# Norms that make u by token halves, and an up-projection whose head takes four products of the first half

## The chip, the cores and the metric

The kernel runs on one core of a Trainium2 chip. The metric is the device time of one execution in microseconds (us). The engines are TensorE (PE, matmuls; PEld, its weight loads), VectorE (DVE), ScalarE (ACT), GpSimd (POOL) and SyncE (SP, which issues DMAs). Each works through its own instructions in the order in which they are written; between engines semaphores set the order.

## The reference, cut to what matters

One inference step of a two-layer trunk on 512 prompt tokens and 32 sample tokens, 544 in all, with 1024 features in float32. Each layer has a half-step SwiGLU feed-forward part, a token-mixing part, and a second half-step feed-forward part. Each part begins with a modulated norm; the feed-forward parts go on with an up-projection.

```python
def rmsnorm(x, g):
    y = x * rsqrt(mean(x * x, axis=-1, keepdims=True) + EPS)
    return y * g

def swiglu(u, w_up, w_down):
    h = u @ w_up
    a, b = split(h, 2, axis=-1)
    return (silu(a) * b) @ w_down

u = rmsnorm(x, ng[0]) * (1.0 + sc1) + sh1
x = x + 0.5 * g1 * swiglu(u, w_ffn_up[l, 0], w_ffn_down[l, 0])
...                                     # norm 1 and the token mixing
u = rmsnorm(x, ng[2]) * (1.0 + sc3) + sh3
x = x + 0.5 * g3 * swiglu(u, w_ffn_up[l, 1], w_ffn_down[l, 1])
```

## The kernel before

Features lie on the 128 partitions, in `KT` = 8 tiles, and tokens along the free axis: `T` = 544, `HALF` = 272, of which `TP` = 512 are the prompt. The first half holds tokens 0 to 271, the second 272 to 543 (the prompt's end at 512, and the samples).

**A norm** (`norm(l, n)`, n = 0, 1, 2) needs three engines. TensorE adds the squares (`sum_squares`). ScalarE makes the roots `rs` from them by a Ln and an Exp with scale -0.5, each behind a table load. VectorE multiplies each of the eight tiles of x by `rs` into u (`un_done` counts these). ScalarE then scales each tile of u in place with its modulation factor and adds the shift, an Identity activation with two per-partition operands (`up_done` counts these). VectorE modulates the sample columns by itself (`us_done`). Norm 1, in front of the token mixing, does the Exp, the eight products and the eight scalings twice, once for each half; norms 0 and 2, in front of the two feed-forward parts, do them once over the whole width. In norm 0 the scalings also wait for `mod_ready`, the modulation factors, for which TensorE works through panels of `w_ada`.

**An up-projection** (`ffn`) goes over 22 panels (q = 0 to 21) of weights, 128 columns of a and 128 of b each. Every panel is a 2 x 2 block product (feature halves by token halves) made in seven products by Strassen's scheme (Winograd's form): M1 = first feature half by first token half, M2 = second feature half by first token half, and M6, M7, M5, M4, M3, which use sums of weights (`wsum`, made by GpSimd in `block_sums`) and sums of token blocks (`tsum`, made by VectorE, counted by `t_sums`). A product is four matmuls of 128 x 128 by 272 columns; `wi_pe` counts products, and `up_product(q, name)` gives the place of a product in the order of the first two panels, where it isn't the regular one. M1 and M2 add up in one bank, `bx` (bank 0 for even panels, 3 for odd). M1 is needed alone as well, so ScalarE copies it out to `first_out` before M2 may be added (`wi_act` counts ScalarE's work on a panel: that copy, SiLU of the first half, SiLU of the second). VectorE adds `first_out` to M6 (`second_out`), to M7 and so on (`wi_dve` counts six such steps); M7 goes into M6's bank, so it waits for the first of them. At the end of a panel VectorE multiplies the two halves of the hidden value into `hid` (stored in `proj`).

The order of TensorE's products is written out by hand. For q >= 2 it is M1, M6, M2, M7, M5, M4, M3. The head of an up-projection is other: M1 of panel 0, M1 of panel 1, M2 of panel 0, then M6, M7, M5, M4, M3 of panel 0, and after them M6, M2, M7, M5, M4, M3 of panel 1. In the first feed-forward part products of the modulation (`modulation`, with panels of `w_ada`) stand between panels, one of them between panels 0 and 1.

Weights come through a ring of four slots by SyncE's DMAs in a fixed order; GpSimd makes a panel's weight sums as soon as its panel is there and the room is free, for panel 1 after the third token sum, for panel 2 after M3 of panel 0.

There are four heads in an execution: norm 0 and norm 2 of layers 0 and 1. The middle norm (norm 1) is followed by the input projection, not by such a head.

Of the kernel before, what the change touches and what calls it, by code (L numbers as in the profile page):

```python
# [19 lines left out]
P = 128  # L20
# [4 lines left out]
T = TP + TS  # L25
# [86 lines left out]

U0 = (0, 8, 24)

# [4 lines left out]
def up_product(q, name):  # L119

    if q < 2:
        return {"M1": (1, 2), "M2": (3, 10), "M6": (4, 9), "M7": (5, 11), "M5": (6, 12), "M4": (7, 13),
                "M3": (8, 14)}[name][q]
    return 7 * q + ("M1", "M6", "M2", "M7", "M5", "M4", "M3").index(name) + 1
# [105 lines left out]
def build(nc, xT, cT, cst_d, lp_d, pages_d, w_ada, w_up, w_down, w_in, w_gate, w_branch, w_out,  # L230
          cache_d, o_y, o_k, o_v, o_conv, o_shift, o_wkv, o_pool):
    ctx = ExitStack()
    with ctx:
# [30 lines left out]
        def carve(at, *shape):  # L264
# [6 lines left out]
            if len(shape) == 4:  # L271
# [92 lines left out]
                    u[:, :, :].rearrange("p a (b n) -> p (a b) n", n=HALF),  # L364
                    y[:, :, :].rearrange("p a (b n) -> p (a b) n", n=HALF))
        turned_mod = ptmp[:, 256:512]
        gate1, gate2 = gt[:, 0, 0:HALF], gt[:, 0, HALF:T]
# [87 lines left out]
        sum_done = signal("square_sums", 3)  # L455
        rt_done = signal("roots", 4)
        un_done = signal("normed", 32)
        up_done = signal("u_prompt", 32)
        us_done = signal("u_sample", 3)
# [198 lines left out]
        def _(pe_):  # L658
# [60 lines left out]
            def ffn(l, f):  # L719
# [20 lines left out]
                for q in range(FT):  # L740
# [17 lines left out]
                    if q == 0:  # L758
                        panel(l, f"up{f}", place)
                        product(bx, w(0, 0), tok(0, 0), True, u0=0)  # L760
                        s1 = panel(l, f"up{f}", up_place(f, 1))
                        product(3, lambda k: ring[:, s1, k * 256:k * 256 + P], tok(0, 0), True)
                        pe_.wait_ge(wi_act.sem, wi_act.upto(l, 3 * unit + 1))
                        product(bx, w(4, 0), tok(4, 0), False, u0=4)
                    if q >= 2:
                        panel(l, f"up{f}", place)
                        pe_.wait_ge(wi_act.sem, wi_act.upto(l, 3 * (unit - 2) + 2))
                        product(bx, w(0, 0), tok(0, 0), True)
# [5 lines left out]
                    if f == 0 and q - 1 in CHUNK_DONE:  # L774
                        turn_modulation(l, CHUNK_DONE[q - 1])
                    if q:
                        pe_.wait_ge(wi_act.sem, wi_act.upto(l, 3 * unit + 1))
                        product(bx, w(4, 0), tok(4, 0), False)
# [589 lines left out]
        def _(act):  # L1368
# [43 lines left out]
            def norm(l, n):  # L1412
                if l == n == 0:
                    for k in range(KT):
                        if k % 4 == 0:
                            act.wait_ge(x_half_loaded[k // 4].sem, 16)
                        square(l, n, k, k)
                    act.wait_ge(const_loaded.sem, 16)
                act.wait_ge(sum_done.sem, sum_done.upto(l, n + 1))

                link(l, f(halves(rs[:, :]), ps[:, SUM_BANK[n]:SUM_BANK[n] + 2, 0:HALF], ACT.Ln, scale=1.0 / D_MODEL, bias=cst[:, BIAS:BIAS + 1]))
                for a, b in ((0, HALF), (HALF, T)) if n == 1 else ((0, T),):
                    f(rs[:, a:b], rs[:, a:b], ACT.Exp, scale=-0.5).then_inc(rt_done.sem, 1)
                if n == 0:
                    copy_modulation(l, CHUNK - 1)
                    copy_modulation(l, 2 * CHUNK - 1)
                    act.wait_ge(mod_ready.sem, mod_ready.upto(l, 1))
                for i, (a, b) in enumerate(((0, HALF), (HALF, TP)) if n == 1 else ((0, TP),)):
                    for k in range(KT):
                        act.wait_ge(un_done.sem, un_done.upto(l, U0[n] + 8 * i + k + 1))  # L1430
                        f(u[:, k, a:b], u[:, k, a:b], ACT.Identity, scale=mod_a[:, 8 * n + k, 0:1],
                          bias=mod[:, 24 * n + k, 0:1]).then_inc(up_done.sem, 1)

            def ffn(l, n):
                norm(l, 2 * n)

                for q in range(FT):
                    unit, bx = n * FT + q, 3 * (q % 2)
                    if n == 0 and q - 1 in CHUNK_DONE:
                        copy_modulation(l, CHUNK * CHUNK_DONE[q - 1] + CHUNK - 1)  # L1440
                    act.wait_ge(wi_pe.sem, wi_pe.upto(l, 7 * unit_of(f"up{n}", 0) + up_product(q, "M1")))
                    if q:
                        act.wait_ge(wi_dve.sem, wi_dve.upto(l, 6 * (unit - 1) + 4))
                    f(first_out, ps[:, bx, 0:HALF], ACT.Copy).then_inc(wi_act.sem, 1)
                    act.wait_ge(wi_pe.sem, wi_pe.upto(l, 7 * unit_of(f"up{n}", 0) + up_product(q, "M2")))
                    act.wait_ge(h_done.sem, h_done.upto(l, unit))
                    f(gate1, ps[:, bx, 0:HALF], ACT.Silu).then_inc(wi_act.sem, 1)
                    act.wait_ge(wi_dve.sem, wi_dve.upto(l, 6 * unit + 5))
                    f(gate2, c12, ACT.Silu).then_inc(wi_act.sem, 1)
                if n == 0:  # L1450
                    copy_modulation(l, 9 * CHUNK - 1)
                seven(l, 2 * n)
# [184 lines left out]
        def _(dve):  # L1637
# [27 lines left out]
            def norm(l, n):  # L1665
                if l == 0 and n == 0:
                    for k in range(1, 6):
                        add_squares(l, n, k)
                for i, (a, b) in enumerate(((0, HALF), (HALF, T)) if n == 1 else ((0, T),)):
                    dve.wait_ge(rt_done.sem, rt_done.upto(l, (1, 2, 4)[n] + i))  # L1670
                    for k in range(KT):
                        tt_(u[:, k, a:b], x[:, k, a:b], rs[:, a:b], MUL).then_inc(un_done.sem, 1)
                if n == 0:
                    keep_modulation(l, 0)
                    keep_modulation(l, 1)
                    modulation_factors(l, 2, (0,), ())
                dve.wait_ge(un_done.sem, un_done.upto(l, U0[n] + (16 if n == 1 else 8)))
                us = u[:, :, TP:T].rearrange("p k (s t) -> p k s t", s=NSEQ)
# [114 lines left out]
            def ffn(l, n):  # L1793
                norm(l, 2 * n)

                dve.wait_ge(up_done.sem, up_done.upto(l, U0[2 * n] + 4))
                dve.wait_ge(us_done.sem, us_done.upto(l, 2 * n + 1))
                b11, b12, b21, b22 = u[:, 0:4, 0:HALF], u[:, 0:4, HALF:T], u[:, 4:8, 0:HALF], u[:, 4:8, HALF:T]
                tt_(tsum[:, 0], b12, b11, SUB).then_inc(t_sums.sem, 1)
                dve.wait_ge(up_done.sem, up_done.upto(l, U0[2 * n] + 8))  # L1800
                dve.wait_ge(t_sums.sem, t_sums.upto(l, 4 * n + 1))
# [3 lines left out]
                for q in range(FT):  # L1805
# [10 lines left out]

                    scalar(1)
                    products("M6")
                    tt_(second_out, first_out, ps[:, by, 0:HALF], ADD).then_inc(wi_dve.sem, 1)
                    if q == 0:  # L1820
# [4 lines left out]
                    products("M7")  # L1825
                    tt_(third_out, first_out, ps[:, by, 0:HALF], ADD).then_inc(wi_dve.sem, 1)
                    products("M5")
                    own_done(2)
                    tt_(third_out, third_out, ps[:, bz, 0:HALF], ADD).then_inc(wi_dve.sem, 1)
                    products("M4")  # L1830
                    tt_(c21, first_out, ps[:, by, 0:HALF], ADD).then_inc(wi_dve.sem, 1)
                    products("M3")
# [631 lines left out]
```

## Time and the profile before

| what | value |
|---|---|
| time, median of 3 runs | 3265.43 us (3261.36 to 3266.7) |
| span of the profiled execution | 3264.3 us, 42565 instructions |
| mean granted TensorE clock | 0.989 of full |
| TensorE busy | 3181.2 us, 97% of the span |
| chain that ended last | PE 92%, DVE 3%, ACT 3%, DMA 1%, issue 1% |

The profiled execution has no time of its own beside its span; the span is the time from its first to its last instruction, and it lies 1.1 us under the median of the runs. A matmul of 272 columns in float32 stands as two records in the trace, so a product has eight. The granted clock is a share of 2.4 GHz: 1.00 is that, 0.50 is 1.2 GHz. `L1378` is ScalarE's helper for every activation, `L1648` VectorE's for tensor-tensor, `L660` TensorE's for matmuls, and `L629` GpSimd's weight sums; the tiles tell which step it is (`ws` holds `rs`, `first_out` and the other sums; `y` holds `tsum`).

### The profile page before, as it was taken

How to read it: one execution, taken by the hardware profiler on the slowest of the kernel's cores; microseconds unless marked ns; L12 is line 12 of the kernel's file. 1: busy time of each engine (PE TensorE's matmuls, PEld its weight loads, DVE VectorE, ACT ScalarE, POOL GpSimd, SP SyncE). 2: the span in 40 equal slices, each digit the busy share in tenths (PEclk: the TensorE clock that was granted, in tenths of full speed). 3: DMA queues.
4: the chain of work that ended last, by engine and by line, in shares of the span. 5: the costliest groups of instructions: out<-in, count | busy, mean ns of one | idle time of the engine just before them, and what ended most of it. 6: DMA issues, size and time to landing. Idle time of an engine off the chain costs nothing.

```text
span 3264.3 us, 42565 instructions
## 1 busy us (share of the span) xinstructions
PE 3181.2 (97%) x17648; PEld 2514.6 (77%) x17648; DVE 1156.8 (35%) x2169; ACT 469.7 (14%) x844; POOL 856.3 (26%) x741
## 2 busy tenths in 40 slices
PE   7999999999999999999989999999999999999998
PEld 4777887677777778888867778876777777788787
DVE  3222322353232463344232223324433234633432
ACT  2000002413110120000020000034021111200000
POOL 2333330210000234344333333311100003343442
PEclk9999999999999999999999999999999999999999
DMA  6444323431111222222254443233311103222221
GB/s 262 181 161 175 113 81 104 142 120 43 45 50 49 83 77 91 78 79 83 85 220 173 157 174 106 88 111 116 120 49 50 49 33 108 74 81 78 78 81 63
DMA packets 72288, 335.32 MB, mean 103 GB/s; under 512 B 10401, under 2 KB 27553, under 8 KB 38945
## 3 DMA queue, kind: packets, MB, share of 16 engines
q1 hardware_dynamic: 63360, 312.03, 26.4%
q0 software_dynamic: 6176, 16.79, 1.7%
q10 hardware_dynamic: 2560, 3.80, 0.3%
q8 instruction: 140, 2.29, 0.3%
q14 instruction: 52, 0.42, 0.0%
HBM read 326.55 MB, written 6.02 MB: 102 GB/s over the span
## 4 chain that ended last, share of the span: by engine, by line
PE 92%; DVE 3%; ACT 3%; DMA 1%; issue 1%; SPq 0%; DVEq 0%; ACTq 0%
PE ps L660 91%; ACT ws L1378 1%; DVE ws L1648 1%; ACT L1378 1%; DVE proj L1648 1%; DMA lp<-params 0%; DMA ring<-w_up 0%; DVE ws L1651 0%; DMA ring<-w_ada 0%; DVE y L1648 0%; DVE x L1651 0%; ACT proj L1378 0%; DVE masked_room L1994 0%; PE ps L715 0%; ACT u L1378 0%
## 5 line engine op out<-in xcount | busy, mean ns | idle before, releaser
L660 PE MATMUL ps<-u,ring 128*128 128x272 f32 x4608 | 1160.1, 402 | 31.4 <-ACT u L1378 19.7
L660 PEld LDWEIGHTS ps<-u,ring 128*128 128x128 f32 x4608 | 869.8, 193 | 252.5 <-issue 57.3
L1648 DVE TENSOR_TENSOR ws<-ws,ps 128x272 f32<-128x272 f32 (+2 forms) x778 | 346.7, 451 | 1518.6 <-PE ps L660 1509.1
L629 POOL TENSOR_TENSOR masked_room<-ring 128x512 f32<-128x512 f32 (+1 forms) x76 | 96.0, 1263 | 1363.3 <-DVE pause L2320 694.4
L660 PE MATMUL ps<-y,ring 128*128 128x272 f32 x1376 | 352.9, 394 | 2.9 <-DVE proj L1648 2.9
L1378 ACT ACTIVATE ws<-ps 128x272 f32<-128x272 f32 (+1 forms) x398 | 155.1, 396 | 1354.0 <-PE ps L660 1353.7
L660 PE MATMUL ps<-y,masked_room 128*128 128x272 f32 x1296 | 316.0, 393 | 6.7 <-DVE ws L1648 6.7
L660 PE MATMUL ps<-y,ws 128*128 128x272 f32 x1296 | 315.9, 393 | 1.2 <-DVE ws L1648 1.2
L660 PEld LDWEIGHTS ps<-y,ring 128*128 128x128 f32 x1376 | 262.3, 191 | 58.6 <-DVE proj L1648 4.4
L660 PEld LDWEIGHTS ps<-y,masked_room 128*128 128x128 f32 x1296 | 245.4, 190 | 60.3 <-issue 9.9
L660 PEld LDWEIGHTS ps<-y,ws 128*128 128x128 f32 x1296 | 245.7, 190 | 54.2 <-issue 4.0
L629 POOL TENSOR_TENSOR ws<-ring 128x512 f32<-128x512 f32 (+1 forms) x76 | 94.3, 1241 | 620.0 <-PE ps L660 346.2
L1378 ACT ACTIVATE ws<-ws 128x272 f32<-128x272 f32 (+4 forms) x170 | 107.2, 634 | 828.9 <-DVE ws L1648 775.1
L660 PE MATMUL ps<-proj,ring 128*128 128x272 f32 x832 | 200.5, 393 | 1.4 <-DVE proj L1648 1.4
L660 PEld LDWEIGHTS ps<-proj,ring 128*128 128x128 f32 x832 | 157.7, 190 | 35.4 <-DVE proj L1648 2.3
L660 PE MATMUL ps<-ws 64*64 64x64 f32 (+6 forms) x2656 | 173.6, 265 | 2.4 <-DVE ws L2025 2.1
L617 POOL DMA_DIRECT2D ws<-cache x128 | 68.8, 537 | 384.7 <-PE ps L660 324.1
L660 PEld LDWEIGHTS ps<-ws 64*64 64x64 f32 (+5 forms) x2656 | 124.2, 138 | 53.7 <-issue 36.4
L1648 DVE TENSOR_TENSOR proj<-ws 128x272 f32<-128x272 f32 x176 | 162.2, 941 | 6.2
L660 PE MATMUL ps<-u,ws 128*128 128x272 f32 x576 | 142.4, 392 | 0.0
L660 PE MATMUL ps<-u,masked_room 128*128 128x272 f32 x576 | 142.4, 392 | 0.0
L660 PEld LDWEIGHTS ps<-u,ws 128*128 128x128 f32 x576 | 109.4, 190 | 22.6
(195 smaller groups left out, 2613.2 us busy)
## 6 DMA issues: line engine op xcount, KB each, us to landing
ring<-w_up SPq DMA_DIRECT2D x88, 1024.0 KB, 4.8
ring<-w_ada SPq DMA_DIRECT2D x72, 1024.0 KB, 4.9
ring<-w_down SPq DMA_DIRECT2D x32, 1024.0 KB, 4.7
ring<-w_gate SPq DMA_DIRECT2D x32, 1024.0 KB, 4.8
ring<-w_in SPq DMA_DIRECT2D x22, 1024.0 KB, 4.7
ws<-cache SPq DMA_DIRECT2D x128, 128.0 KB, 3.1
ws<-cache POOLq DMA_DIRECT2D x128, 128.0 KB, 3.4
ring<-w_down SPq DMA_DIRECT2D x16, 768.0 KB, 4.1
```

The costliest lines, as they stand in the source:

```text
L617: pool.dma_start(cache[:, n % 4, pg, :], page(l, n, numbers[n % 4][pg]))\
L629: nc.gpsimd.tensor_tensor(sums[:, 0], a21, a22, ALU.add).then_inc(w_sums.sem, 1)
L660: return nc.tensor.matmul(out, lhsT, rhs, start=start, stop=stop, skip_group_check=skip)
L1378: return nc.scalar.activation(out, in_, func, **kw)
L1648: return V.tensor_tensor(out, a, b, op)
```

## The change

Norms 0 and 2 now work by token halves like norm 1: one Exp, eight products and eight scalings for the first half, then the same for the second. `U0`, `rt_done`, `un_done` and `up_done` count accordingly. In the head of an up-projection TensorE's order becomes M1 of panel 0, M1 of panel 1, M2 of panel 0, M2 of panel 1, and then M6, M7, M5, M4, M3 of panel 0 and M6, M7, M5, M4, M3 of panel 1. For M2 of panel 1 to come this early, ScalarE copies M1 of panel 1 right behind M1 of panel 0, to a room of its own (`head_out`, signalled by `head_first`), and VectorE adds from that room in panel 1.

```diff
--- before.py
+++ after.py
@@ -110,7 +110,7 @@
 NLP = SBR + 1
 
 
-U0 = (0, 8, 24)
+U0 = (0, 16, 32)
 
 
 SUM_BANK = (3, 3, 6)
@@ -119,8 +119,8 @@
 def up_product(q, name):
 
     if q < 2:
-        return {"M1": (1, 2), "M2": (3, 10), "M6": (4, 9), "M7": (5, 11), "M5": (6, 12), "M4": (7, 13),
-                "M3": (8, 14)}[name][q]
+        return {"M1": (1, 2), "M2": (3, 4), "M6": (5, 10), "M7": (6, 11), "M5": (7, 12), "M4": (8, 13),
+                "M3": (9, 14)}[name][q]
     return 7 * q + ("M1", "M6", "M2", "M7", "M5", "M4", "M3").index(name) + 1
 
 
@@ -363,6 +363,7 @@
         hid_sums = (ws[:, 0:15 * HALF].rearrange("p (s n) -> p s n", n=HALF),
                     u[:, :, :].rearrange("p a (b n) -> p (a b) n", n=HALF),
                     y[:, :, :].rearrange("p a (b n) -> p (a b) n", n=HALF))
+        head_out = ws[:, 0:HALF]
         turned_mod = ptmp[:, 256:512]
         gate1, gate2 = gt[:, 0, 0:HALF], gt[:, 0, HALF:T]
         c12, c21 = gt[:, 1, 0:HALF], gt[:, 1, HALF:T]
@@ -453,9 +454,10 @@
         sq_done = signal("squares", 24)
         sq_sum = signal("squares_added", 3 * 5)
         sum_done = signal("square_sums", 3)
-        rt_done = signal("roots", 4)
-        un_done = signal("normed", 32)
-        up_done = signal("u_prompt", 32)
+        rt_done = signal("roots", 6)
+        un_done = signal("normed", 48)
+        up_done = signal("u_prompt", 48)
+        head_first = signal("second_panel_first_product", 2)
         us_done = signal("u_sample", 3)
         t_sums = signal("token_sums", 2 * 4)
         h_sums = signal("hidden_sums", 2 * 13)
@@ -762,6 +764,8 @@
                         product(3, lambda k: ring[:, s1, k * 256:k * 256 + P], tok(0, 0), True)
                         pe_.wait_ge(wi_act.sem, wi_act.upto(l, 3 * unit + 1))
                         product(bx, w(4, 0), tok(4, 0), False, u0=4)
+                        pe_.wait_ge(head_first.sem, head_first.upto(l, f + 1))
+                        product(3, lambda k: ring[:, s1, (4 + k) * 256:(4 + k) * 256 + P], tok(4, 0), False)
                     if q >= 2:
                         panel(l, f"up{f}", place)
                         pe_.wait_ge(wi_act.sem, wi_act.upto(l, 3 * (unit - 2) + 2))
@@ -773,7 +777,7 @@
                     product(by, ws_(1), ts_(1), True)
                     if f == 0 and q - 1 in CHUNK_DONE:
                         turn_modulation(l, CHUNK_DONE[q - 1])
-                    if q:
+                    if q >= 2:
                         pe_.wait_ge(wi_act.sem, wi_act.upto(l, 3 * unit + 1))
                         product(bx, w(4, 0), tok(4, 0), False)
                     pe_.wait_ge(t_sums.sem, t_sums.upto(l, 4 * f + 3))
@@ -1419,13 +1423,13 @@
                 act.wait_ge(sum_done.sem, sum_done.upto(l, n + 1))
 
                 link(l, f(halves(rs[:, :]), ps[:, SUM_BANK[n]:SUM_BANK[n] + 2, 0:HALF], ACT.Ln, scale=1.0 / D_MODEL, bias=cst[:, BIAS:BIAS + 1]))
-                for a, b in ((0, HALF), (HALF, T)) if n == 1 else ((0, T),):
+                for a, b in ((0, HALF), (HALF, T)):
                     f(rs[:, a:b], rs[:, a:b], ACT.Exp, scale=-0.5).then_inc(rt_done.sem, 1)
                 if n == 0:
                     copy_modulation(l, CHUNK - 1)
                     copy_modulation(l, 2 * CHUNK - 1)
                     act.wait_ge(mod_ready.sem, mod_ready.upto(l, 1))
-                for i, (a, b) in enumerate(((0, HALF), (HALF, TP)) if n == 1 else ((0, TP),)):
+                for i, (a, b) in enumerate(((0, HALF), (HALF, TP))):
                     for k in range(KT):
                         act.wait_ge(un_done.sem, un_done.upto(l, U0[n] + 8 * i + k + 1))
                         f(u[:, k, a:b], u[:, k, a:b], ACT.Identity, scale=mod_a[:, 8 * n + k, 0:1],
@@ -1438,13 +1442,17 @@
                     unit, bx = n * FT + q, 3 * (q % 2)
                     if n == 0 and q - 1 in CHUNK_DONE:
                         copy_modulation(l, CHUNK * CHUNK_DONE[q - 1] + CHUNK - 1)
-                    act.wait_ge(wi_pe.sem, wi_pe.upto(l, 7 * unit_of(f"up{n}", 0) + up_product(q, "M1")))
-                    if q:
-                        act.wait_ge(wi_dve.sem, wi_dve.upto(l, 6 * (unit - 1) + 4))
-                    f(first_out, ps[:, bx, 0:HALF], ACT.Copy).then_inc(wi_act.sem, 1)
+                    if q != 1:
+                        act.wait_ge(wi_pe.sem, wi_pe.upto(l, 7 * unit_of(f"up{n}", 0) + up_product(q, "M1")))
+                        if q:
+                            act.wait_ge(wi_dve.sem, wi_dve.upto(l, 6 * (unit - 1) + 4))
+                        f(first_out, ps[:, bx, 0:HALF], ACT.Copy).then_inc(wi_act.sem, 1)
+                    if q == 0:
+                        act.wait_ge(wi_pe.sem, wi_pe.upto(l, 7 * unit_of(f"up{n}", 0) + up_product(1, "M1")))
+                        f(head_out, ps[:, 3, 0:HALF], ACT.Copy).then_inc(head_first.sem, 1)
                     act.wait_ge(wi_pe.sem, wi_pe.upto(l, 7 * unit_of(f"up{n}", 0) + up_product(q, "M2")))
                     act.wait_ge(h_done.sem, h_done.upto(l, unit))
-                    f(gate1, ps[:, bx, 0:HALF], ACT.Silu).then_inc(wi_act.sem, 1)
+                    f(gate1, ps[:, bx, 0:HALF], ACT.Silu).then_inc(wi_act.sem, 2 if q == 1 else 1)
                     act.wait_ge(wi_dve.sem, wi_dve.upto(l, 6 * unit + 5))
                     f(gate2, c12, ACT.Silu).then_inc(wi_act.sem, 1)
                 if n == 0:
@@ -1666,15 +1674,15 @@
                 if l == 0 and n == 0:
                     for k in range(1, 6):
                         add_squares(l, n, k)
-                for i, (a, b) in enumerate(((0, HALF), (HALF, T)) if n == 1 else ((0, T),)):
-                    dve.wait_ge(rt_done.sem, rt_done.upto(l, (1, 2, 4)[n] + i))
+                for i, (a, b) in enumerate(((0, HALF), (HALF, T))):
+                    dve.wait_ge(rt_done.sem, rt_done.upto(l, 2 * n + i + 1))
                     for k in range(KT):
                         tt_(u[:, k, a:b], x[:, k, a:b], rs[:, a:b], MUL).then_inc(un_done.sem, 1)
                 if n == 0:
                     keep_modulation(l, 0)
                     keep_modulation(l, 1)
                     modulation_factors(l, 2, (0,), ())
-                dve.wait_ge(un_done.sem, un_done.upto(l, U0[n] + (16 if n == 1 else 8)))
+                dve.wait_ge(un_done.sem, un_done.upto(l, U0[n] + 16))
                 us = u[:, :, TP:T].rearrange("p k (s t) -> p k s t", s=NSEQ)
 
                 def by_seq(v):
@@ -1793,11 +1801,11 @@
             def ffn(l, n):
                 norm(l, 2 * n)
 
-                dve.wait_ge(up_done.sem, up_done.upto(l, U0[2 * n] + 4))
+                dve.wait_ge(up_done.sem, up_done.upto(l, U0[2 * n] + 12))
                 dve.wait_ge(us_done.sem, us_done.upto(l, 2 * n + 1))
                 b11, b12, b21, b22 = u[:, 0:4, 0:HALF], u[:, 0:4, HALF:T], u[:, 4:8, 0:HALF], u[:, 4:8, HALF:T]
                 tt_(tsum[:, 0], b12, b11, SUB).then_inc(t_sums.sem, 1)
-                dve.wait_ge(up_done.sem, up_done.upto(l, U0[2 * n] + 8))
+                dve.wait_ge(up_done.sem, up_done.upto(l, U0[2 * n] + 16))
                 dve.wait_ge(t_sums.sem, t_sums.upto(l, 4 * n + 1))
                 tt_(tsum[:, 1], b22, tsum[:, 0], SUB).then_inc(t_sums.sem, 1)
                 tt_(tsum[:, 2], b22, b12, SUB).then_inc(t_sums.sem, 1)
@@ -1814,21 +1822,25 @@
                     def own_done(k):
                         dve.wait_ge(wi_dve.sem, wi_dve.upto(l, 6 * unit + k))
 
-                    scalar(1)
+                    if q == 1:
+                        dve.wait_ge(head_first.sem, head_first.upto(l, n + 1))
+                    else:
+                        scalar(1)
+                    first = head_out if q == 1 else first_out
                     products("M6")
-                    tt_(second_out, first_out, ps[:, by, 0:HALF], ADD).then_inc(wi_dve.sem, 1)
+                    tt_(second_out, first, ps[:, by, 0:HALF], ADD).then_inc(wi_dve.sem, 1)
                     if q == 0:
                         dve.wait_ge(t_sums.sem, t_sums.upto(l, 4 * n + 2))
                         tt_(tsum[:, 3], b21, tsum[:, 1], SUB).then_inc(t_sums.sem, 1)
                     if n == 0 and q - 1 in CHUNK_DONE:
                         keep_modulation(l, CHUNK_DONE[q - 1])
                     products("M7")
-                    tt_(third_out, first_out, ps[:, by, 0:HALF], ADD).then_inc(wi_dve.sem, 1)
+                    tt_(third_out, first, ps[:, by, 0:HALF], ADD).then_inc(wi_dve.sem, 1)
                     products("M5")
                     own_done(2)
                     tt_(third_out, third_out, ps[:, bz, 0:HALF], ADD).then_inc(wi_dve.sem, 1)
                     products("M4")
-                    tt_(c21, first_out, ps[:, by, 0:HALF], ADD).then_inc(wi_dve.sem, 1)
+                    tt_(c21, first, ps[:, by, 0:HALF], ADD).then_inc(wi_dve.sem, 1)
                     products("M3")
                     tt_(c12, second_out, ps[:, bz, 0:HALF], ADD).then_inc(wi_dve.sem, 1)
                     own_done(4)
```

## Rows read from the trace of the kernel before

**Rows 1.** The page, part 1: busy time, share of the span, instructions.
```profile
PE 3181.2 (97%) x17648; PEld 2514.6 (77%) x17648; DVE 1156.8 (35%) x2169; ACT 469.7 (14%) x844; POOL 856.3 (26%) x741
```

**Rows 2.** Timeline, head B: start us, us, engine, line, operation, output<-input, count [idle before].
```profile
1204.19 0.66 ACT L1378 ACTIVATE ws<-ws 128x544 f32<-128x544 f32 x1
...
1205.90 5.75 ACT L1378 ACTIVATE u<-u,mod,mod_a 128x512 f32<-128x512 f32 x8 [1.06 <-DVE u L1648]
...
1206.86 8.06 PE L660 MATMUL ps<-u,ring 128*128 128x272 f32 x24 [4.78 <-ACT u L1378]
...
1211.56 0.37 ACT L1378 ACTIVATE ws<-ps 128x272 f32<-128x272 f32 x1
...
1214.76 2.00 PE L660 MATMUL ps<-y,masked_room 128*128 128x272 f32 x8
...
1217.44 3.91 PE L660 MATMUL ps<-y,masked_room 128*128 128x272 f32 x16 [0.69 <-DVE ws L1648]
```

**Rows 3.** Timeline, middle norm of layer 0.
```profile
505.77 0.75 ACT L1378 ACTIVATE ws<-ws 128x272 f32<-128x272 f32 x2
506.33 5.72 DVE L1648 TENSOR_TENSOR u<-x,ws 128x272 f32<-128x272 f32 x16 [4.59 <-ACT ws L1378]
506.81 7.98 ACT L1378 ACTIVATE u<-u,mod,mod_a 128x272 f32<-128x272 f32 x16 [0.29 <-DVE u L1648]
...
507.57 12.93 PE L660 MATMUL ps<-u,ring 128*128 128x272 f32 x48 [3.90 <-ACT u L1378]
```

**Rows 4.** Stretch of 1 us at head B: length, PE busy, granted clock, DMA share, GB/s.
```profile
1211.00:1212.00 1.00, 1.00 (x4) 0.72 0.00 0
```

**Rows 5.** Timeline, head B, panels 0 and 1.
```profile
1223.02 2.00 PE L660 MATMUL ps<-u,masked_room 128*128 128x272 f32 x8
...
1224.85 2.00 PE L660 MATMUL ps<-y,ws 128*128 128x272 f32 x8
...
1225.16 1.27 POOL L629 TENSOR_TENSOR masked_room<-ring 128x512 f32<-128x512 f32 x1 [3.76 <-PE ps L660]
1225.41 2.75 DVE L1648 TENSOR_TENSOR proj<-ws 128x272 f32<-128x272 f32 x2
...
1228.65 3.68 PE L660 MATMUL ps<-y,ws 128*128 128x272 f32 x15
```

**Rows 6.** Timeline, head A.
```profile
35.28 5.75 ACT L1378 ACTIVATE u<-u,mod,mod_a 128x512 f32<-128x512 f32 x8 [1.06 <-DVE mod_a L1651]
...
41.47 6.95 PE L660 MATMUL ps<-u,ring 128*128 128x272 f32 x16 [1.74 <-DMA ring<-w_up]
...
58.91 1.02 DVE L1648 TENSOR_TENSOR proj<-ws 128x272 f32<-128x272 f32 x2
...
59.45 2.10 PE L660 MATMUL ps<-y,ws 128*128 128x272 f32 x8
...
63.22 3.83 PE L660 MATMUL ps<-y,ws 128*128 128x272 f32 x16
```

**Rows 7.** Timeline, head C.
```profile
1658.29 5.75 ACT L1378 ACTIVATE u<-u,mod,mod_a 128x512 f32<-128x512 f32 x8 [1.95 <-DVE mod_a L1651]
...
1663.94 0.38 ACT L1378 ACTIVATE ws<-ps 128x272 f32<-128x272 f32 x1
...
1666.31 2.00 PE L660 MATMUL ps<-y,masked_room 128*128 128x272 f32 x8
...
1677.50 2.10 PE L660 MATMUL ps<-y,ws 128*128 128x272 f32 x8
...
1681.27 3.83 PE L660 MATMUL ps<-y,ws 128*128 128x272 f32 x16
```

**Rows 8.** Timeline before head C.
```profile
1651.93 1.94 PE L660 MATMUL ps<-ring,csil 128*32 128x256 f32 x16 [2.66 <-DMA ring<-w_ada]
```

**Rows 9.** Stretches of 1 us before head C, columns as in rows 4.
```profile
1651.00:1652.00 1.00, 0.07 (x4) 0.94 0.99 418
...
1655.00:1656.00 1.00, 0.87 (x16) 0.85 0.97 410
```

## The prediction

> **What bounds the kernel now.** I began with the page: TensorE is busy for 97% of the span [rows 1], so it sets the time, and a change can move the end only where TensorE stands still or runs below its full clock. The change touches four places, the first microseconds of the four up-projections. I call them heads: A and B are the first and second of layer 0, C and D those of layer 1. I read the timeline of each, then the timeline of the middle norm, which already works by halves and so gives prices, and last the stretches with the granted clock.
>
> At B the chain runs through ScalarE [rows 2]: the Exp of the roots at 1204.19, the first scaling of u (Identity) at 1205.90, TensorE's first product at 1206.86. TensorE makes M1 of panel 0 and M1 of panel 1, then M2 of panel 0. M2 adds into the bank of M1, so it first waits for ScalarE's copy of M1 (`first_out`). That copy stands in ScalarE's queue behind all eight scalings: they end at 1205.90 + 5.75 = 1211.65, and the copy starts at 1211.56. One product takes 1223.02 to 1224.85, 1.83 us [rows 5]; M6 starts at 1214.76 straight behind M2, so M2 began at 1212.93. TensorE set that moment, not the copy: the two M1 ran mostly at the lower clock level, 1.2 of 2.4 GHz, until about 1211.56 (mean 0.72 in 1211 to 1212) [rows 4]. After M6, M7 waits for VectorE's first addition, 0.69 us idle [rows 2]. M6 to M7 is thus 2.68, not 1.83.
>
> One panel later VectorE holds B up once more [rows 5]: it has two multiplications of hidden values in its queue, 2.75 us from 1225.41, and only then the addition that lets M7 of panel 1 start, at 1228.65. M6 and M2 of panel 1, from 1224.85, are the cover of that stretch. D repeats B row for row, so one of the two stands here. At A and C the same pair takes 1.02 us, and M7 of panel 1 follows M2 with no stall, 3.77 us after M6 [rows 6, 7].
>
> **The change, part by part.** *Norm by halves.* VectorE makes 16 products where it made 8, ScalarE 16 scalings where it made 8, and one Exp more. The middle norm is the price list [rows 3]: from its first Exp (505.77) to the first scaling 1.04, to the first matmul 1.80; 16 scalings take 7.98 us, VectorE's 16 products 5.72, less than that, so they hide under the scalings. At B the whole-tile form needs 1.71 and 2.67 for these two steps. So TensorE starts 0.87 earlier (1205.99). But ScalarE's queue is in order, and both copies stand behind all 16 scalings. Those begin at 1204.19 + 1.04 = 1205.23 and end at 1213.21; the copy starts 0.09 before that, at 1213.12, takes 0.37, and M2 follows some 0.16 later (C: copy 1663.94, M2 at 1666.31 - 1.83 = 1664.48, so 0.54 from the copy's start) [rows 7]: 1213.66 against 1212.93. **First term, B: +0.73; D, read the same way, the same.** The two M1 took 1206.86 to 1212.93, 4.7 us of it at the low level; started 0.87 earlier, with the level rising at the same moment, they end near 1212.5; the earlier start buys a wait of 1.2 us.
>
> At C the first scaling waits for the modulation factors, 1658.29, in either form, and M2 already waits for the copy. 7.98 in place of 5.75 is paid in full: **+2.23** [rows 3, 7]. At A the scalings start at 35.28 and would end at 43.26, but the second M1 starts only at 41.47, when its panel has landed, and runs at the low clock to about 45 [rows 6]: **0**. First term together: 0.73 + 0.73 + 2.23 = 3.7.
>
> *M2 of panel 1 moves to the head.* It must wait for its own copy (`head_out`, about 0.4 us on ScalarE, done while M2 of panel 0 runs, so free; only the first SiLU is queued behind it). M6 of panel 0 and all behind it on TensorE then come one product later: **second term, 4 x 1.83 = +7.3**. It would be hidden if M6 were waiting for the token sums, but M6 starts straight behind M2 at B and C. The sums end later now, but from the last scaling at B, 1213.2, to the new M6 at 1217.3 there are 4 us for the one sum that M6 then still lacks. GpSimd's second block of weight sums waits for the third of them, and has the 10 us from M6 of panel 0 to M6 of panel 1 [rows 2, 5]. No DMA is added or moved.
>
> *What panel 1 gives back.* Without M2 there, M7 of panel 1 can start 2.68 after M6 where it started 3.77 after: **third term, -1.09 at A and at C, -2.2 together** [rows 2, 6, 7]. At B and D it gives nothing back: M7 waits for VectorE's pair, which hangs on M3 of panel 0, so the 1.83 us merely turns into idle time of TensorE [rows 5]. Cover is taken from the place that needs it and put in a place without a hole.
>
> Sum: A 0 + 1.83 - 1.09 = +0.7; B +2.6; C 2.23 + 1.83 - 1.09 = +3.0; D +2.6; together +8.9.
>
> *Clock at C.* M2 began at 1664.48 before, so the second M1 was over by then; it will be over a little sooner, and M2 comes at 1666.7: an idle of at least 2.2 us. An idle of 2.66 just before 1651.93 was followed by the low level from 1651.88 to 1655.30 [rows 8, 9]. If this comes behind the new gap, up to 3.4 us at half rate lose 1.7; if not, 0. I take half, +0.9. At B and D the new gap is 1.2 us, and I take none.
>
> Total +9.8 on a span of 3264.3. The record has no separate time for the profiled execution; its span lies 1.1 below the median of the three runs, 3265.43. Carried over: 3275.2, and I say 3275.
>
> *Bounds of the scaling.* If the half-wide scaling kept up with VectorE's products (5.72 in all, 0.36 each) the first term would be -0.5 at B and D (TensorE's own end of the two M1) and 0 at C: total about 4.2. If it cost as much as a whole one (0.72), 16 would take 11.5: A +1, B and D +4.3, C +5.8, total about 21. The middle norm has the very instruction at 0.50 [rows 3], and I take that.
>
> The Trainium skill (ScalarE: Activation LUTs, What ACT_TABLE_LOAD costs) gives an activation with a per-partition bias about 280 ns and 0.833 ns per element, of which 93 ns overlap with the next; this speaks against halves, yet less than the rows do: it makes 0.40 us of a half and 0.61 of a whole tile, where the rows show 0.50 and 0.72. By its figures, as an estimate, the 16 scalings would take 6.4 and the total would be about 6. I go by the rows.
>
> **The rivals.** *Cheap halves.* ScalarE's first term shrinks to nothing because the scalings in these heads run near VectorE's rate: total 4 to 6, so 3270 to 3271. Against it: the measured 7.98.
>
> *The copies aren't held.* This is the case on the other side, not slower: ScalarE serves the copy of M1 after the first eight scalings (B: near 1209.3), so M2 starts when TensorE is done with the M1. Then B and D have 1.83 - 0.5 each, C +0.3, A +0.7, in all +3.7: 3269, within the bound. It decides once the first term is under 1.3 us in all. Against it: the order of ScalarE's instructions in `norm` and `ffn` is fixed, and the copy of before also stood behind its last scaling.
>
> *A short pair at B and D.* If the two multiplications there take 1.02, as at A and C, each gives back 1.1: 7.6 with the clock, 3273; without the clock 6.7, at the bound. Speaking for the long pair: GpSimd starts its sums at 1225.16, beside it [rows 5], and is released by M3 of panel 0 after the change too. The Trainium skill (GPSIMD Engine Reference, Specifications) says that GpSimd shares its SBUF interfaces with VectorE's two-input instructions; with that rule the pair stays long, and the trace agrees as far as 2.75 against 1.02 goes.
>
> *More clock lost.* If the gaps in B, C and D all bring the low level, 1.7 each: 8.9 + 5.1 = 14, so 3279.
>
> **How the numbers follow.** A measurement of this kernel can tell about 0.2%, 6.5 us, from no change; three runs spread over 5.3. Chances: forecast (7 to 12 us) 0.67; cheap halves 0.11; copies not held 0.05; short pair 0.07; more clock lost 0.10. Slower by over 0.2%: most of the forecast, 0.59, all of the last, and a little of the short pair: 0.71. Within 0.2%: the two cheap cases, the rest of the short pair and the forecast's lower edge, where a fast phase of the clock takes some us off: 0.26. Faster: no step gives a gain of 6.5 us; 0.03 for what I don't see. The range: the cheap cases at their upper end, 3269, to more clock lost with a little on top, 3281.
>
> **What would show it.** In the changed profile: at B the first matmul under 2 us after the first Exp; ScalarE's 16 scalings near 8 us and the two copies only behind them; TensorE idle between the second M1 and M2; two M2 in a row, then M6 with no gap; at B and D some 2 us of TensorE idle before M7 of panel 1, put down to VectorE; at A and C under 1. I am wrong if the copies come before the last scaling, if the half scalings take under 0.4, or if the pair at B no longer ends last.

## The result, and the profile after

Before 3265.38 us (median of 7 runs, 3260.94 to 3267.02), after 3274.07 us (7 runs, 3271.42 to 3277.04): 8.7 us slower, ratio 1.003 with a 95% interval of 1.002 to 1.0039. The profiled execution has a span of 3274.1 us, 9.8 more than before. Its own time was 3275.78, so some 1.7 us lie around a span; the 1.1 in the sum of the prediction compared a span with the median of other executions.

The timeline of head B after the change answers to [rows 2] and [rows 5]:

```profile
1204.58 0.75 ACT L1382 ACTIVATE ws<-ws 128x272 f32<-128x272 f32 x2
1205.04 6.21 DVE L1656 TENSOR_TENSOR u<-x,ws 128x272 f32<-128x272 f32 x16 [4.49 <-ACT ws L1382]
1206.01 7.97 ACT L1382 ACTIVATE u<-u,mod,mod_a 128x272 f32<-128x272 f32 x16 [0.68 <-DVE u L1656]
...
1206.76 6.47 PE L662 MATMUL ps<-u,ring 128*128 128x272 f32 x16 [4.29 <-ACT u L1382]
...
1213.89 0.65 ACT L1382 ACTIVATE ws<-ps 128x272 f32<-128x272 f32 x2
...
1214.31 3.93 PE L662 MATMUL ps<-u,ring 128*128 128x272 f32 x16 [1.08 <-ACT ws L1382]
...
1218.09 2.00 PE L662 MATMUL ps<-y,masked_room 128*128 128x272 f32 x8
...
1220.77 3.91 PE L662 MATMUL ps<-y,masked_room 128*128 128x272 f32 x16 [0.69 <-DVE ws L1656]
...
1228.18 2.00 PE L662 MATMUL ps<-y,ws 128*128 128x272 f32 x8
...
1228.49 1.27 POOL L631 TENSOR_TENSOR masked_room<-ring 128x512 f32<-128x512 f32 x1 [6.85 <-PE ps L662]
1228.74 2.74 DVE L1656 TENSOR_TENSOR proj<-ws 128x272 f32<-128x272 f32 x2
...
1231.97 3.90 PE L662 MATMUL ps<-y,ws 128*128 128x272 f32 x16 [1.79 <-DVE ws L1656]
```

Read it against the first Exp, which stands at 1204.58 here and at 1204.19 before. The first M1 comes 2.18 behind it (before 2.67). The sixteen scalings take 7.97, and the two copies (1213.89, x2) stand behind the last of them. TensorE finishes the second M1 and waits 1.08 for ScalarE. Then both M2 run (1214.31, x16), M6 follows without a gap, M7 with the old 0.69. In panel 1 M6 starts at 1228.18 and M7 only at 1231.97, 1.79 idle, held by VectorE's pair of 2.74 us, beside which GpSimd works from 1228.49.

Head C after the change (beside [rows 7]), the same view:

```profile
1660.46 7.97 ACT L1382 ACTIVATE u<-u,mod,mod_a 128x272 f32<-128x272 f32 x16 [1.50 <-DVE mod_a L1659]
...
1668.33 0.66 ACT L1382 ACTIVATE ws<-ps 128x272 f32<-128x272 f32 x2
...
1668.76 3.94 PE L662 MATMUL ps<-u,ring 128*128 128x272 f32 x16 [1.31 <-ACT ws L1382]
...
1672.53 2.00 PE L662 MATMUL ps<-y,masked_room 128*128 128x272 f32 x8
...
1683.72 2.10 PE L662 MATMUL ps<-y,ws 128*128 128x272 f32 x8
...
1686.52 3.90 PE L662 MATMUL ps<-y,ws 128*128 128x272 f32 x16 [0.69 <-DVE ws L1656]
```

And head A (beside [rows 6]):

```profile
35.35 7.97 ACT L1382 ACTIVATE u<-u,mod,mod_a 128x272 f32<-128x272 f32 x16 [1.06 <-DVE mod_a L1659]
...
41.56 7.25 PE L662 MATMUL ps<-u,ring 128*128 128x272 f32 x24 [2.13 <-DMA ring<-w_up]
...
48.66 2.00 PE L662 MATMUL ps<-y,masked_room 128*128 128x272 f32 x8
...
59.84 2.10 PE L662 MATMUL ps<-y,ws 128*128 128x272 f32 x8
...
62.64 3.90 PE L662 MATMUL ps<-y,ws 128*128 128x272 f32 x16 [0.69 <-DVE ws L1656]
```

At both, M7 of panel 1 waits only for M6's addition, 2.80 behind M6 where it was 3.77.

Where the time went, by how far each point lies behind the same point before:

| point | after - before, us | added on the way |
|---|---|---|
| A, first scaling | +0.07 | |
| A, M7 of panel 1 | -0.58 | head A: -0.65 |
| middle norm of layer 0, first Exp | -0.50 | |
| B, first Exp | +0.39 | middle norm: +0.89 |
| B, M7 of panel 1 | +3.32 | head B: +2.93 |
| C, first scaling | +2.17 | before C: -1.15 |
| C, M7 of panel 1 | +5.25 | head C: +3.08 |
| D, first Exp | +6.78 | middle norm of layer 1, mostly: +1.53 |
| D, M7 of panel 1 | +9.77 | head D: +2.99 |

Not all of these lines are heads that lose. *A* wins 0.65 because the low clock ended sooner. Stretches of 1 us (length, PE busy, granted clock, DMA share, GB/s), first after the change, then before:

```profile
44.00:45.00 1.00, 1.00 (x5) 0.70 0.98 412
45.00:46.00 1.00, 1.00 (x6) 1.00 1.07 451
```

```profile
44.00:45.00 1.00, 1.00 (x4) 0.50 1.05 444
47.00:48.00 1.00, 1.00 (x4) 0.69 0.06 25
```

The low level ends within 44 to 45 after the change, and within 47 to 48 before; some 3 us of products run at 2.4 instead of 1.2 GHz. *The middle norms*, which the change doesn't touch, lose what the clock took there: their first 48 matmul records took 12.93 in layer 0 before [rows 3] and take this long now, in layers 0 and 1 (timeline):

```profile
507.06 13.79 PE L662 MATMUL ps<-u,ring 128*128 128x272 f32 x48 [3.90 <-ACT u L1382]
```

```profile
2130.91 14.23 PE L662 MATMUL ps<-u,ring 128*128 128x272 f32 x48 [3.87 <-ACT u L1382]
```

Neither A's gain nor this loss can be put down to the change. In the traces of the runs below that leave the norms' idle time as it was (`e1` to `e4` and `e7`), the same 48 records of a middle norm take from 12.67 to 14.23; `e3`, a form of the changed kernel, has 12.90 and 12.96. Head A, from its first scaling to M7 of panel 1, takes 26.52 in `e1`, where the low level ended within 45 to 46, and 28.85 in `e3`, where it lasted past 48.

*Before C* TensorE waits for panels of `w_ada`, and part of a delay is lost in that wait, which is 1.13 shorter now. The chain that ended last, after and then before (start, us, what):

```profile
1648.85 7.68 DMA ring<-w_ada
```

```profile
1645.53 8.81 DMA ring<-w_ada
```

### The profile page after: what moved, and what is told of

Same layout as the page of the kernel before. It is cut to its first block, busy times and chain, and to the rows that moved or that the text cites. A ratio compares the mean times of both kernels' runs of the same rounds, so it can differ in the third digit from the quotient of the medians.

```text
span 3274.1 us, 42629 instructions
## 1 busy us (share of the span) xinstructions
PE 3184.5 (97%) x17648; PEld 2516.0 (77%) x17648; DVE 1157.0 (35%) x2201; ACT 479.0 (15%) x880; POOL 851.8 (26%) x741
## 4 chain that ended last, share of the span: by engine, by line
PE 91%; DVE 4%; ACT 3%; issue 1%; DMA 1%; SPq 0%; DVEq 0%; ACTq 0%
PE ps L662 90%; ACT ws L1382 1%; DVE ws L1656 1%; ACT L1382 1%; DVE proj L1656 1%; ACT u L1382 1%; DMA lp<-params 0%; DMA ring<-w_up 0%; DVE ws L1659 0%; DMA ring<-w_ada 0%; DVE y L1656 0%; DVE x L1659 0%; ACT proj L1382 0%; DVE masked_room L2006 0%; PE ps L717 0%
## 5 line engine op out<-in xcount | busy, mean ns | idle before, releaser
L1382 ACT ACTIVATE ws<-ws 128x272 f32<-128x272 f32 (+3 forms) x174 | 107.5, 623 | 842.2 <-DVE ws L1656 788.4
L662 PEld LDWEIGHTS ps<-u,masked_room 128*128 128x128 f32 x576 | 109.4, 190 | 22.6
```

The source lines that it names most:

```text
L662: return nc.tensor.matmul(out, lhsT, rhs, start=start, stop=stop, skip_group_check=skip)
L1382: return nc.scalar.activation(out, in_, func, **kw)
```

## The experiments

Each run was timed against the kernel before on the same chip, 11 runs each (8 of `e6_after_full_clock`). To keep clock and chance in other stages out, I read from each trace the length of a head: for B and D from the norm's first Exp to M7 of panel 1, for C from the first scaling to M7 of panel 1. A is left out, because its length follows the low level, as said above. The changed kernel was not timed again beside the runs; its row is from the result. Between two of the variants the times alone often can't decide, so the argument rests on the lengths.

| kernel | B, us | D, us | C, us | median time | ratio to before (95%) |
|---|---|---|---|---|---|
| before | 24.46 | 24.42 | 22.98 | 3265.4 to 3266.4 | |
| changed | 27.39 | 27.41 | 26.06 | 3274.07 | 1.003 (1.002 to 1.0039) |
| e1_halves_only | 25.58 | 25.57 | 25.20 | 3270.31 | 1.0014 (1.0005 to 1.0023) |
| e2_order_only | 26.46 | 26.10 | 24.55 | 3269.10 | 1.0014 (1.0004 to 1.0023) |
| e3_copy_between | 25.86 | 26.06 | 24.63 | 3270.95 | 1.0019 (1.001 to 1.0028) |
| e7_m2_behind_m6 | 26.47 | 26.47 | 25.14 | 3270.13 | 1.0016 (1.0006 to 1.0025) |
| e4_gpsimd_later | 26.29 | 26.30 | 26.06 | 3272.38 | 1.002 (1.0011 to 1.0029) |
| e5_before_full_clock | 23.98 | 23.97 | 23.89 | 3260.11 | 0.9983 (0.9974 to 0.9992) |
| e6_after_full_clock | 29.10 | 29.09 | 26.32 | 3274.24 | 1.0026 (1.0016 to 1.0037) |
| e8_before_clock_gpsimd | 23.85 | 23.86 | 23.91 | 3259.41 | 0.9982 (0.9973 to 0.9991) |
| e9_costs_removed | 24.32 | 24.34 | 25.32 | 3264.22 | 0.9998 (0.9989 to 1.0007) |
| e10_halves_old_order | 29.26 | 26.47 | 24.95 | 3267.61 | 1.0004 (0.9995 to 1.0013) |

**Half of the change each.** The kernel before with the diff's norm lines alone:

```diff
-U0 = (0, 8, 24)
+U0 = (0, 16, 32)
...
-                for a, b in ((0, HALF), (HALF, T)) if n == 1 else ((0, T),):
+                for a, b in ((0, HALF), (HALF, T)):
                     f(rs[:, a:b], rs[:, a:b], ACT.Exp, scale=-0.5).then_inc(rt_done.sem, 1)
```

> The kernel before, with norms 0 and 2 by halves and TensorE's order as it was. My theory (the copy of M1 stands behind sixteen scalings): the first term alone, about +4 us of span over the kernel before (3268). From the first Exp to M7 of panel 1, B and D take 24.4 us before and 27.4 after the change; here 25.4. At C, from the first scaling to M7 of panel 1, 23.0 before, 26.1 after; here 25.2. At A no change but for the clock. Rival (halves are cheap, all of the loss lies in TensorE's order): B and D 24.0 to 24.5, C 23, span as before.

```profile
1204.51 0.75 ACT L1378 ACTIVATE ws<-ws 128x272 f32<-128x272 f32 x2
...
1213.82 0.38 ACT L1378 ACTIVATE ws<-ps 128x272 f32<-128x272 f32 x1
...
1214.25 2.10 PE L660 MATMUL ps<-u,ring 128*128 128x272 f32 x8 [0.82 <-ACT ws L1378]
```

B is 1.12 longer, D 1.15, C 2.22: the copy stands behind the last scaling, and M2 waits for it (0.82 idle). The first theory holds, 4.6 us in the medians. Next, the rest of the diff without the norm lines:

```diff
+                        pe_.wait_ge(head_first.sem, head_first.upto(l, f + 1))
+                        product(3, lambda k: ring[:, s1, (4 + k) * 256:(4 + k) * 256 + P], tok(4, 0), False)
```

> The kernel before, with whole norms and TensorE's new order and the second copy. My theory (M2 of panel 1 is taken from a place that it covers and put where there is no hole): second and third term, about +5.2 us of span (3269.5); B and D 24.4 + 1.83 = 26.3 from the first Exp to M7 of panel 1, C 23.0 + 0.74 = 23.7 from the first scaling, with M7 of panel 1 some 1.8 us idle at B and D and 0.7 at A and C. Rival (M2 fills a wait in the head, all of the loss is the late copy): B and D 24.4, C 23.0, span as before.

```profile
1205.63 10.05 PE L662 MATMUL ps<-u,ring 128*128 128x272 f32 x32 [4.78 <-ACT u L1382]
...
1210.32 0.37 ACT L1382 ACTIVATE ws<-ps 128x272 f32<-128x272 f32 x1
...
1225.62 2.00 PE L662 MATMUL ps<-y,ws 128*128 128x272 f32 x8
...
1229.41 1.84 PE L662 MATMUL ps<-y,ws 128*128 128x272 f32 x7 [1.80 <-DVE ws L1656]
```

The copy (1210.32) is done while the M1 still run; four products go in a row (x32) with no wait filled, and M7 of panel 1 idles 1.80. B is 2.00 longer, D 1.68, C 1.57; C was to be 0.74 longer, but there the first M1 ran at the low level (granted clock 0.50 from 1658 to 1661) and the second then waited 0.28 for its panel. The medians add up to 4.6 + 3.4 = 8.0, against 8.7 for the whole, with an interval of about 3 us either way on each; the lengths add up to 3.12 against 2.93 at B and to 2.83 against 2.99 at D.

**Taking one cost out of the changed kernel.** The first copy goes behind the twelfth scaling:

```diff
                     for k in range(KT):
+                        if n != 1 and i == 1 and k == 4:
+                            head_copy(l, n // 2, 0)
                         act.wait_ge(un_done.sem, un_done.upto(l, U0[n] + 8 * i + k + 1))
```

> The changed kernel, with ScalarE's copy of M1 of panel 0 put behind the twelfth of the sixteen scalings, the second copy where it was. My theory: M2 of panel 0 starts when TensorE is done with the two M1, near 1.1 us sooner at B, 0.9 at D, 1.2 at C, nothing at A; B and D 26.4 from the first Exp to M7 of panel 1, C 24.9 from the first scaling, span about 3271. Rival (the copy is not what M2 waits for, or the token sums take its place and hold M6): B and D stay at 27.4, C at 26.1.

```profile
1208.36 9.94 PE L662 MATMUL ps<-u,ring 128*128 128x272 f32 x32 [4.29 <-ACT u L1382]
...
1213.56 0.38 ACT L1382 ACTIVATE ws<-ps 128x272 f32<-128x272 f32 x1
...
1218.13 2.00 PE L662 MATMUL ps<-y,masked_room 128*128 128x272 f32 x8
```

Now the four products run without a wait for ScalarE, and B is 1.53 shorter than the changed kernel, D 1.35, C 1.43, somewhat more than expected. Then M2 of panel 1 goes into the gap between M6 and M7 of panel 0:

```diff
                     product(by, ws_(1), ts_(1), True)
+                    if q == 0:
+                        pe_.wait_ge(head_first.sem, head_first.upto(l, f + 1))
+                        product(3, lambda k: ring[:, s1, (4 + k) * 256:(4 + k) * 256 + P], tok(4, 0), False)
```

> The changed kernel, with M2 of panel 1 put between M6 and M7 of panel 0, where TensorE waits 0.69 us for VectorE's addition. My theory (what counts is whether M2 stands where there is a hole): the hole is covered, 0.85 less in each head; B and D 26.5 from the first Exp to M7 of panel 1, C 25.2 from the first scaling, span about 3270.7. Rival (M2 of panel 1 costs the same anywhere in the head): 27.4, 26.1 and 3274.

```profile
1214.86 2.00 PE L662 MATMUL ps<-y,masked_room 128*128 128x272 f32 x8
...
1216.69 2.00 PE L662 MATMUL ps<-u,ring 128*128 128x272 f32 x8
...
1218.53 3.83 PE L662 MATMUL ps<-y,masked_room 128*128 128x272 f32 x16
```

M6, M2 and M7 follow each other at 1.83, and the 0.69 is gone: 0.92 shorter at B, C and nearly so at D (0.94). The same product costs less where something waits. Third, GpSimd's sums of panel 2 come later at B and D:

```diff
                         pool.wait_ge(wi_pe.sem, wi_pe.upto(l, free))
+                    if unit - 2 == UNIT0["up1"]:
+                        pool.wait_ge(h_done.sem, h_done.upto(l, FT + 1))
```

> The changed kernel; at B and D GpSimd's weight sums of panel 2 wait until VectorE's two multiplications of panel 0 are done. My theory (what holds M7 of panel 1 at B and D is that pair, long because GpSimd works beside it): the pair takes 1.02 us where it took 2.74, M7 of panel 1 waits only for M6's addition, 0.69 idle where it was 1.79; B and D 26.3 us from the first Exp to M7 of panel 1, where the changed kernel has 27.4, and the time about 2.2 us less. Rival (GpSimd has no part in it): pair and lengths unchanged.

```profile
1228.78 2.00 PE L664 MATMUL ps<-y,ws 128*128 128x272 f32 x8
...
1229.34 1.02 DVE L1658 TENSOR_TENSOR proj<-ws 128x272 f32<-128x272 f32 x2
...
1231.47 1.84 PE L664 MATMUL ps<-y,ws 128*128 128x272 f32 x7 [0.69 <-DVE ws L1658]
```

The pair takes 1.02 and M7 waits 0.69: 1.10 shorter at B and 1.11 at D, C unchanged. The time was to fall by 2.2 and is 1.7 lower. The pair was the bound there, and GpSimd's work beside it made it long.

**Who sets the start of M2, clock or copy?** Idle matmuls keep TensorE at work in the wait for the norm; both kernels:

```diff
                 m.then_inc(sum_done.sem, 1)
+                for _ in range((0, 8, 9)[n]):
+                    mm(ps[:, 1, 0:256], cmat(ONES), cst[:, 0:256])
```

> The kernel before, with 9 idle matmuls (ones by constants, into a free bank) behind the square sums of norm 2 and 8 behind those of norm 1, so that TensorE works while it would wait. My theory (in the kernel before TensorE's low clock sets the start of M2 at B and D, and the copy is done earlier): the granted clock stays at 1.00 over B and D, M2 moves to the end of the copy, B and D 23.8 us from the first Exp to M7 of panel 1 instead of 24.4; the two middle norms give up to 1.7 us each as well; time near 3261. Rival (the clock costs nothing there): 24.4 and no change in time.

> The changed kernel with the same idle matmuls. My theory (with halves, ScalarE's copy sets the start of M2 and TensorE's clock no longer does): the granted clock is at 1.00 while the two M1 run, they end earlier, and the wait before M2 grows by as much; B and D stay at 27.4 us from the first Exp to M7 of panel 1; only the middle norms give 2 to 3 us each; time near 3269. Rival (TensorE's clock still sets the heads): B and D shrink by 2 us or more each, time near 3265.

In the kernel before, with them, M2 of panel 0 at B waits for the copy, where it followed the second M1 without a gap:

```profile
1209.18 2.10 PE L660 MATMUL ps<-u,ring 128*128 128x272 f32 x8 [0.55 <-ACT ws L1380]
```

Head B of the changed kernel with them, timeline and stretches of 1 us:

```profile
1201.38 3.98 PE L662 MATMUL ps<-u,ring 128*128 128x272 f32 x16 [0.42 <-ACT u L1384]
...
1208.51 0.65 ACT L1384 ACTIVATE ws<-ps 128x272 f32<-128x272 f32 x2
...
1208.93 5.62 PE L662 MATMUL ps<-u,ring 128*128 128x272 f32 x16 [3.57 <-ACT ws L1384]
```

```profile
1203.00:1204.00 1.00, 1.00 (x6) 1.00 0.00 0
1209.00:1210.00 1.00, 1.00 (x4) 0.87 0.00 0
1211.00:1212.00 1.00, 1.00 (x4) 0.50 0.00 0
```

Before the change the full clock shortens B by 0.48 and D by 0.45, and the time by about 6. After it, the two M1 take 3.98 instead of 6.47, and M2 starts no sooner for it: 9.75 behind the first Exp, 9.73 without the idle matmuls. So the copy sets M2. But my figure of 27.4 failed: TensorE now idles 3.57, the granted clock falls to 0.50 just behind that, the two M2 take 5.62 instead of 3.93, and B and D end up 1.7 longer. The median stayed where it was, 5 above what I expected, though the profiled execution was a short one (span 3267.4); where the longer executions lose the rest no trace shows.

**A version that beats both, and whether halves can pay.** The kernel before with the idle matmuls and GpSimd's later sums, the two edits just shown:

> The kernel before with both: idle matmuls behind the square sums of norms 1 and 2, and GpSimd's sums of panel 2 behind the pair at B and D. My theory: B and D 23.4 us from the first Exp to M7 of panel 1 (0.6 from the clock, 0.36 from the wait before M7), up to 1.7 in each middle norm; time near 3260, below both kernels. Rival (these waits are made up elsewhere): time as before, 3265.

B and D take 23.85, not 23.4: the stall before M7 of panel 1 that I wanted to win was only 0.13 (M2 to M7 1.96 instead of 1.83). At 3259.41 it has the lowest median here, 0.18% under the kernel before, but `e5` alone has 3260.11 and can't be told from it: nearly all of the gain is the clock. Then the changed kernel with the same two edits and both copies moved forward, and halves with TensorE's old order, where only the first copy moves:

```diff
                     for k in range(KT):
+                        if n != 1 and i == 1 and k in (0, 4):
+                            head_copy(l, n // 2, k // 4)
```

> The changed kernel with its costs taken out: ScalarE copies M1 of panel 0 behind the eighth scaling and M1 of panel 1 behind the twelfth, the idle matmuls keep TensorE's clock up, and GpSimd's sums of panel 2 come behind the pair at B and D. My theory: now the last of the sixteen scalings and the token sum behind it hold M6, some 11.3 us behind the first Exp at B and D, where the kernel before with the same two aids has 10.0; M2 of panel 1 fills that wait, and M7 of panel 1 comes 12.8 behind M6: 24.1 at B and D against 23.85. At A the second copy waits for a panel and holds the last scalings, some 1.5 more. Time 3261 to 3262, no better than whole norms with the same aids (3259.4). Rival (the halves pay once the copies are out of the way): B and D under 23.4, time under 3258.

> Halves with the same aids (the copy behind the eighth scaling, idle matmuls, GpSimd's later sums), but TensorE's order as it was: M2 of panel 1 behind M6 of panel 1. My theory: M6 waits for the token sums as in the run beside it, about 11.1 us behind the first Exp, with nothing to fill the wait, and M7 of panel 1 comes 13.8 behind M6: 24.9 at B and D, time 3262 to 3263. Here the head has a hole, so here the four products of the first half are worth their place, 0.8 a head. Rival (M2 of panel 1 in the head costs 1.8 whatever stands around it): B and D 23 or less.

```profile
1204.49 8.02 PE L664 MATMUL ps<-u,ring 128*128 128x272 f32 x32 [0.43 <-ACT u L1386]
...
1213.74 2.07 PE L664 MATMUL ps<-y,masked_room 128*128 128x272 f32 x8 [1.23 <-DVE y L1667]
```

```profile
1203.13 5.83 PE L662 MATMUL ps<-u,ring 128*128 128x272 f32 x24 [0.43 <-ACT u L1382]
...
1212.10 3.96 PE L662 MATMUL ps<-y,masked_room 128*128 128x272 f32 x8 [3.14 <-DVE y L1660]
```

And in that last head a stretch of 1 us behind the wait:

```profile
1212.00:1213.00 1.00, 0.90 (x2) 0.50 0.00 0
```

M6 now waits for VectorE's token sums (y), 11.5 and 11.2 behind the first Exp where whole norms have 10.0. With the four products TensorE waits 1.23, with three 3.14, and with that longer wait the clock fell, so D took 26.47 and B 29.26. Here the head does have a hole, and the four products were worth 2.13 and 4.94 where I gave them 0.8; most of that is the clock, since M6 to M7 of panel 1 took 15.30 and 18.08 with three and 13.84 in `e8`. B and D still take 24.3 against 23.85 with whole norms. The times came 2 to 3 us above my figure in `e9` and 5 to 6 in `e10`, and neither kernel can be told from the kernel before. C is 1.4 longer in `e9` than in `e8`: there the second copy waits for the second M1, made at the low level (granted clock 0.50 in 1659 to 1660), and holds the last four scalings, so that the sixteen take 9.79. I did not follow up the rest.

## Why the prediction was right

*The sign and the sum.* 3275 was forecast, 3274.07 measured; the span grew by 9.8, as the sum had it. The sum agrees better than its parts do.

*First term (the copies).* Forecast +0.73 at B and D, +2.23 at C, 0 at A. M2 of panel 0 moved from 8.73 to 9.73 behind the first Exp at B, +1.00, and from 6.11 to 8.30 behind the first scaling at C, +2.19. The miss at B is the step from Exp to first scaling, 1.43, where I took 1.04 from the middle norm. GpSimd's sums still run beside VectorE's first products at B; that this is the reason was not tried. M2 then followed the copy's start by 0.42 and not by 0.54. My reading of C before was a little off: M2 stood at 1664.40, straight behind the second M1, and not at 1664.48 behind the copy, which ended at 1664.32. The two ended so close together that the term stands. In the bounds of the scaling A's +1 should be +1.9: a copy near 46.7 puts M2 near 47.2, and M2 stood at 45.26.

*Second term (one product more in the head).* 1.83 forecast; M2 to M6 went from 1.84 to 3.78 at B, +1.94. `e2` shows the term alone, 3.67 where M2 waits for nothing; the other 0.11 is the first product behind the wait (last section).

*Third term (what panel 1 gives back).* Forecast -1.09 at A and C and nothing at B and D. M6 to M7 went from 3.77 to 2.80, -0.97, and from 3.80 to 3.79. `e4` shows that the pair is the reason at B and D.

*Clock at C.* Forecast +0.9, measured none: TensorE idled 1.31 there and not 2.2, since the two M1 ran at the low level (granted clock 0.50 in 1664 to 1665), and the two M2 took 3.94, full speed. `e6` shows a fall of the clock behind such a wait (3.57 idle, B and D +1.7).

*What the sum left out.* A was to lose 0.7 and won 0.65 by the clock; the wait before C took back 1.15; the two middle norms lost about 2.2 (0.86 and 1.30) to a longer low stretch, which the runs show in one execution and not in the next. These and the clock term at C nearly cancel. The runs of either kernel spread over 5 to 6 us, so the agreement to one microsecond is luck; what the traces bear out is +2.9 to +3.1 each at B, C and D, and the experiments which part of it comes from which term.

*The signs.* One of those named ahead failed: the first matmul at B came 2.18 behind the first Exp and not under 2, by the same longer step to the first scaling. The others came.

*The rivals.* Cheap halves: refuted, 7.97 for sixteen scalings in every head. The estimate of 6.4 from the Trainium skill (ScalarE: Activation LUTs, What ACT_TABLE_LOAD costs) counted one per-partition operand, and this scaling has two. The Trainium skill adds about 93 ns for each such operand, which makes, as an estimate, 0.51 us of a half of 272 columns, 0.48 of one of 240, and 7.9 for the sixteen; the traces agree. Copies not held: refuted by `e1` and `e3`. Short pair: refuted, 2.74; `e4` gives the price of having it, 1.1 a head, as that rival said. More clock lost: not in this execution.

## What to carry to other kernels

Halving a tile lets the next engine start sooner, but what sits behind the last half comes later by the fixed cost of each extra instruction (eight more scalings took 2.22 us here); look at what the next engine needs next (here a copy in the same in-order queue, then a sum over all of u), not at its first instruction. A product moved forward pays only if it lands in a hole; ask which wait it covered where it stood. And where a norm lets TensorE idle for 4 us, some idle matmuls kept the clock up and won about 6 us (between 3 and 8) in the kernel whose heads the copy did not bound; where it bound them (`e6`) they won nothing in the median.

## What the runs showed of the hardware

Two VectorE multiplications of 128 x 272 took 2.74 us with GpSimd's tensor-tensor work beside them and 1.02 without (`e4`). In the trace after, the second of them, 1229.98 to 1231.47, ended 0.29 behind a GpSimd instruction that ran from 1229.72 to 1231.18. Taking away one clock loss was followed by another: in `e6` the faster M1 made the wait 3.57 us, and the granted clock fell to 0.50 behind it. And the first product behind an idle TensorE took 1.94 to the next one's start (`e1`, 1214.25 to 1216.19), where it is 1.83 in a row.
